# Weight sums in twos, and softmax steps ahead of weight blocks, in a two-layer encoder step

### Which function is being tuned?

```python
for l in range(DEPTH):
    z = x @ w_in[l]                       # queries, keys, values of four head groups, and a gate
    outs = (fox(...),                     # 4 heads, forget gates, causal
            band(...),                    # 4 heads, own chunk and 8 before, relative bias
            swa(rope(sq), rope(sk), ...), # 4 query heads on 2 key heads, rotary, sinks
            cross(mq, mem @ w_mem_kv[l])) # 4 heads into 256 memory tokens
    y = (concat(outs) * silu(gate)) @ w_out[l]
    x = layer_norm(ALPHA * x + y)
# each head: p = softmax(q k^T * scale + bias or mask);  out = p v
```

### Which lines change?

No computation is added or removed; the order of instructions on ScalarE and VectorE changes. VectorE makes s4 right after s1 and ahead of the low part of s1, in all pairs. In the first pair of a layer block a12 and both late sums are made ahead of work of the first head. In rotary heads score maxima, exponentials and scaling stand ahead of some weight blocks, and low keys and copies of probabilities ahead of the low part of s4. In memory heads the head output and the gate's tanh are taken ahead of a cast each. In the diff the hunks up to `exps(SWA, u + 1)` are ScalarE's, the rest are VectorE's.

```diff
@@ -1137,6 +1137,7 @@
                 act.wait_ge(zd, n + 5)
                 act.copy(split2(GA[:, :]), z2(1)).then_inc(zf[1], 1)
                 block_hi(l * SW_PAIRS, "s2")
+                block_hi(l * SW_PAIRS, "a12")
                 x_sum_hi(l, "t1")
                 x_sum_hi(l, "t4")
 
@@ -1160,8 +1161,8 @@
                 u, vu = l * HEADS + i, l * V_UNITS + i
                 take_probs(FOX if i < GH else BAND, u, vu)
                 take_v(vu)
-                block_hi(a, "a12")
                 if i:
+                    block_hi(a, "a12")
                     act.wait_ge(c_out, taken(a - 1, "c21"))
                 else:
                     act.wait_ge(zf[1], l * (LT // 2) + MEM_TILES // 2 + 3)
@@ -1230,11 +1231,11 @@
 
                 block_hi(a, "a12")
                 copy_product(a)
+                take_late(u - 1, l, at - 1)
                 block_hi(a, "s1")
-                take_late(u - 1, l, at - 1)
-                block_hi(a, "s4")
                 act.wait_ge(c_out, taken(a - 1, "c21"))
                 gate_tanh(u)
+                block_hi(a, "s4")
                 block_hi(a, "a22")
                 exps(MEM, u)
                 block_hi(a + 1, "a11")
@@ -1266,13 +1267,13 @@
                 k_hi(kl, TOK, SWA.cached)
                 block_hi(b, "a22")
                 block_hi(b + 1, "a11")
+                exps(SWA, u, range(2))
                 block_hi(b + 1, "s3")
-                exps(SWA, u, range(3))
+                exps(SWA, u, range(2, NT))
+                scale_probs(SWA, u)
                 block_hi(b + 1, "s2")
-                exps(SWA, u, range(3, NT))
 
                 block_hi(c, "a12")
-                scale_probs(SWA, u)
                 act.wait_ge(c_out, taken(b, "c21"))
                 gate_tanh(u)
                 copy_product(c)
@@ -1293,10 +1294,9 @@
                 copy_product(d)
                 block_hi(d, "s1")
                 block_hi(d, "s4")
-                exps(SWA, u + 1, range(2))
+                exps(SWA, u + 1)
                 if j == 0:
                     block_hi(d, "a22")
-                exps(SWA, u + 1, range(2, NT))
                 if j:
                     block_hi(d, "a22")
                     scale_probs(SWA, u + 1)
@@ -1739,16 +1739,20 @@
                 weight_sum(p, "s2")
                 invert_sums(u)
                 block_lo(p, "s2")
+                block_lo(p, "a12")
                 x_sum_low(l, "t1")
+                weight_sum(p, "s1")
+                weight_sum(p, "s4")
                 x_sum_low(l, "t4")
 
             def after_head(i, l, u, a, dst, done):
 
-                block_lo(a, "a12")
-                weight_sum(a, "s1")
+                if i:
+                    block_lo(a, "a12")
+                    weight_sum(a, "s1")
+                    weight_sum(a, "s4")
+                gate_early(u)
                 block_lo(a, "s1")
-                gate_early(u)
-                weight_sum(a, "s4")
                 block_lo(a, "s4")
                 gate_late(u, OS if i < GH else BD)
                 take_product(a, "u2")
@@ -1777,8 +1781,8 @@
                     .then_inc(q_low, 1)
                 block_lo(b, "a12")
                 weight_sum(b, "s1")
+                weight_sum(b, "s4")
                 block_lo(b, "s1")
-                weight_sum(b, "s4")
                 soft_in(g, u, l, i % GH, places=range(2))
                 block_lo(b, "s4")
                 soft_in(g, u, l, i % GH, places=range(2, NT))
@@ -1883,38 +1887,38 @@
                 rope(KT, r)
                 block_lo(b, "a12")
                 weight_sum(b, "s1")
+                weight_sum(b, "s4")
+                rope_query(GA, r + 1, u)
                 block_lo(b, "s1")
-                rope_query(GA, r + 1, u)
-                weight_sum(b, "s4")
                 if j:
                     gate_late(u - 1, BD)
+                k_lo(kl, TOK, SWA.cached)
                 block_lo(b, "s4")
-                k_lo(kl, TOK, SWA.cached)
                 dve.wait_ge(o_v, 16 * (vu + 1))
                 take_product(b, "u2")
                 take_product(b, "u3", GA)
                 take_product(b, "c11", VT)
                 block_lo(b, "a22")
                 weight_sum(c, "s3")
+                soft_in(SWA, u, l, j, 0, range(2))
                 block_lo(c, "a11")
                 take_product(b, "c22", GA)
                 take_product(b, "u4", VT)
-                soft_in(SWA, u, l, j, 0, range(2))
+                soft_in(SWA, u, l, j, 0, range(2, NT))
                 block_lo(c, "s3")
+                invert_sums(u)
                 take_product(b, "c12", VT)
-                soft_in(SWA, u, l, j, 0, range(2, NT))
+                weight_sum(c, "s2")
                 take_product(b, "c21", GA)
-                weight_sum(c, "s2")
-                invert_sums(u)
                 block_lo(c, "s2")
 
                 block_lo(c, "a12")
                 weight_sum(c, "s1")
+                weight_sum(c, "s4")
+                gate_early(u)
                 block_lo(c, "s1")
-                gate_early(u)
-                weight_sum(c, "s4")
+                take_probs(SWA, u, vu)
                 block_lo(c, "s4")
-                take_probs(SWA, u, vu)
                 dve.wait_ge(vt, vu + 1)
                 dve.wait_ge(o_v, 16 * (vu + 2))
                 take_product(c, "u2")
@@ -1935,17 +1939,16 @@
                 rope_query(VT, r + 2, u + 1)
                 block_lo(d, "a12")
                 weight_sum(d, "s1")
+                weight_sum(d, "s4")
                 block_lo(d, "s1")
-                soft_in(SWA, u + 1, l, j, 1, range(2))
-                weight_sum(d, "s4")
+                soft_in(SWA, u + 1, l, j, 1)
                 block_lo(d, "s4")
-                soft_in(SWA, u + 1, l, j, 1, range(2, NT))
                 gate_early(u + 1)
                 take_product(d, "u2")
                 take_product(d, "u3", GA)
+                invert_sums(u + 1)
                 take_product(d, "c11", VT)
                 if j:
-                    invert_sums(u + 1)
                     take_product(d, "c22", GA)
                     take_product(d, "u4", VT)
                     block_lo(d, "a22")
```

### What does the profiler show before the change?

The page is one execution under the profiler, slowest core; times in us unless marked ns, Lnnn a source line. Parts: engine busy times, 40 slices in busy tenths (PEclk is TensorE's granted clock), DMA queues, the critical chain, the costliest instruction groups (busy, mean ns, idle before and its releaser), DMA issues.

```text
span 1902.0 us, 36207 instructions
## 1 busy us (share of the span) xinstructions
PE 1846.8 (97%) x14704; PEld 1821.2 (96%) x14704; DVE 1485.1 (78%) x2085; ACT 965.3 (51%) x1583; POOL 162.5 (9%) x285
## 2 busy tenths in 40 slices
PE   7999999999999999999999999999999998999996
PEld 6999999999999999999999999999999998999996
DVE  6978887777788886787887777777778888867776
ACT  6455445545445446544573545455554454554444
POOL 0011110000000101000001111000000010100000
PEclk9999999999999999999999999999999999999998
DMA  8623333433323325655664233333332232545563
GB/s 304 225 81 125 123 120 125 125 114 124 103 91 106 110 93 212 220 200 206 219 222 154 77 121 115 118 118 113 109 110 80 95 119 94 181 155 202 198 215 135
DMA packets 71647, 273.83 MB, mean 144 GB/s; under 512 B 10136, under 2 KB 20000, under 8 KB 59184
## 3 DMA queue, kind: packets, MB, share of 16 engines
q1 hardware_dynamic: 44144, 202.12, 31.1%
q0 software_dynamic: 16928, 55.44, 8.7%
q10 hardware_dynamic: 10432, 14.29, 2.1%
HBM read 238.94 MB, written 35.50 MB: 144 GB/s over the span
## 4 chain that ended last, share of the span: by engine, by line
PE 80%; DVE 10%; ACT 5%; issue 4%; DMA 1%; SPq 0%; ACTq 0%; DVEq 0%
PE GB L725 39%; PE GB L637 19%; PE GB L579 8%; PE GB L952 3%; PE AB L708 3%; PE AB L666 3%; DVE WL L1686 2%; ACT WH L1096 2%; DMA WR<-in_wt 1%; PE GB L594 1%; PE AB L677 1%; DVE WR L1675 1%; DVE WR L1671 1%; DVE WR L1679 1%; ACT S L1043 1%
## 5 line engine op out<-in xcount | busy, mean ns | idle before, releaser
L1096 ACT CAST WH<-WR 128x1024 fp32r<-128x1024 f32 x322 | 336.1, 1046 | 479.7 <-DVE WR L1679 141.0
L1686 DVE TENSOR_TENSOR WL<-WR,WH 128x1024 fp32r<-128x1024 f32 x322 | 396.4, 1233 | 184.3 <-ACT WH L1096 182.8
L725 PE MATMUL GB<-XH,WH 128*128 128x272 f32 x1472 | 426.3, 290 | 1.5 <-DVE CS L1699 1.3
L725 PE MATMUL GB<-TLOW,WH 128*128 128x272 f32 x1472 | 424.3, 288 | 0.0
L725 PE MATMUL GB<-XH,WL 128*128 128x272 f32 x1472 | 423.4, 288 | 0.0
L725 PE MATMUL GB<-XL,WH 128*128 128x272 f32 x1472 | 421.0, 290 | 0.0
L725 PEld LDWEIGHTS GB<-XH,WH 128*128 128x128 f32 x1472 | 277.4, 188 | 2.8 <-issue 2.6
L725 PEld LDWEIGHTS GB<-XH,WL 128*128 128x128 f32 x1472 | 277.5, 189 | 0.0
L725 PEld LDWEIGHTS GB<-TLOW,WH 128*128 128x128 f32 x1472 | 277.5, 189 | 0.0
L1012 ACT CAST WH<-WR 128x2048 fp32r<-128x2048 f32 x92 | 175.6, 1908 | 197.7 <-PE GB L637 154.7
L725 PEld LDWEIGHTS GB<-XL,WH 128*128 128x128 f32 x1472 | 274.2, 188 | 0.4
(11 more groups left out here) (281 smaller groups left out, 2910.7 us busy)
## 6 DMA issues: line engine op xcount, KB each, us to landing
WR<-in_wt SPq DMA_DIRECT2D x92, 1024.0 KB, 4.8
WR<-in_wt SPq DMA_DIRECT2D x184, 512.0 KB, 4.2
XR<-out POOLq DMA_DIRECT2D x64, 136.0 KB, 2.7
out<-OY ACTq DMA_DIRECT2D x24, 272.0 KB, 2.2
o_rest<-BD POOLq DMA_DIRECT2D x20, 272.0 KB, 4.4
out<-OY ACTq DMA_DIRECT2D x8, 544.0 KB, 5.7
out<-KT POOLq DMA_DIRECT2D x16, 272.0 KB, 2.4
out<-VT POOLq DMA_DIRECT2D x16, 272.0 KB, 2.4
```

The lines of the kernel that those rows point to most:

```text
L725: mm = pe.matmul(out, w[:, k, :], x[:, k, :], start=(k == 0 and i == 0), stop=(k == KS - 1 and i == 2))
L1096: act.copy(weight_block(p, name)[0], weight_source(name)).then_inc(b_hi, 1)
L1686: dve.tensor_tensor(lo_part, weight_source(name), hi_part.bitcast(F32), ALU.subtract).then_inc(b_lo, 1)
```

### What were the times without the change?

| what | value |
|---|---|
| median of three runs | 1904.24 us |
| profiled execution | 1903.95 us, span 1902.0 us |
| TensorE matmuls busy | 1846.8 us, 97% |
| VectorE busy | 1485.1 us, 78% |
| ScalarE busy | 965.3 us, 51% |
| mean granted TensorE clock | 0.995 |
| the chain that ended last | TensorE 80%, VectorE 10%, ScalarE 5%, issue 4% |

### Faster or slower?

New time over old: 0.9879, so faster.

The changed kernel takes 1882.04 us (median of four, 1880.41 to 1882.28) against 1904.92 us for the kernel before (median of four): the ratio is 0.9879, 95% interval 0.9862 to 0.9896. The profiled execution took 1881.82 us.

The account below looks back on a forecast made before the run. TensorE was taken to bound the kernel, its matmuls filling 1,847 of 1,902 us. Gains of 12 + 2 + 2 us, less 2 to 3 of new waits, made 13 to 14 us: 1,891 us, range 1,884 to 1,899.

Parts of the forecast that it names:

- The step that failed: VectorE, behind s1's sum: the second sum, 1.2 us, fits the 1.17 us gap, so plain heads' low part comes no later.
- The wait for probabilities: TensorE, mostly ahead of a rotary pair's first-head transposes: a chain over 3 us shorter ends nearly all of 12.5 us.
- Head outputs ahead of a cast: Head outputs copied ahead of a 1 us cast should end TensorE's 0.6 us waits for BD, some 2 us.
- The sum itself: Of TensorE's 21.2 us of waits, 12 + 2 + 2 won, less 2 to 3 of new waits: 13 to 14 us.
- the 2 to 3 us of new waits: Rotary pairs: s1's low part behind the query's rotation costs about 1 us at four places; earlier low keys return about as much of 3.0.
- The case for slower: Gap missing in most pairs: s1's low part 1.2 us later in 46 pairs, a third exposed, about 1,908 us; slower, chance 0.05.

### Why the prediction fell short

The direction was right; the size was too small, 13 to 14 us for a measured 22.9 (ratio 0.9879, interval 0.9862 to 0.9896), and the cause was put in the wrong place.

**The main cause is the pairing of the late weight sums.** In the rotary stages VectorE stood idle 1.17 us after the weight sum s1 and again after s4, while ScalarE cast the sum's high part. With s4 made right behind s1 both gaps are filled: VectorE's waits for casts fell from 182.8 to 111.6 us in the whole kernel, and to 99.0 with the pairing alone. With the pairing alone the kernel took 1885.56 us against 1906.0, 20.4 us faster. In the rotary stages VectorE's chain is what releases TensorE, and there it pays: with the pairing in 12 of the 46 pairs, all in rotary stages, the kernel was already 14.2 us faster. In the plain heads behind a layer's first pair TensorE ran 338.9 us before and 338.8 after.

**The step that failed is the price of the pairing.** The prediction said: "The second sum, 1.2 us, fits into this gap, so in plain heads s1's low part should come no later." The gap was read rightly, and the pairing was then priced at nothing, in the rotary stages too: filling the gap was taken as harmless for TensorE, not as VectorE's time won. The 13 to 14 us were summed from the changes of order alone. All order changes without the pairing gave 11.1 us, and the pairing on top of them the other 11.8. VectorE's busy share, 78% over the kernel, hid that in the rotary stages its chain is as long as TensorE's: from 642.3 to 689.0 us VectorE worked 38.8 us and waited 8.3, which is the whole stage, and the chain that ended last runs over VectorE for 27 us of it and over TensorE's matmuls for 2. The Trainium skill (Perfetto Trace Analysis, Optimization Strategy) says that the most-contended engine can change between regimes of a kernel and that gaps on it are to be followed to the semaphore that ends them; this trace agrees on the gaps; by busy time alone TensorE was still ahead in that stage, 41.3 us of 46.7 against VectorE's 38.8.

**The wait for probabilities was taken to be won once its chain was shorter.** The prediction moved a cast and some VectorE operations out of that chain and expected the wait, and nearly all of its 12.5 us, to be gone. The waits for probabilities did go. But a wait that ends is a gain only if the releasing engine has nothing else to deliver late. With the softmax of the first rotary head moved alone, the four stalls of 2.8 us were gone and the kernel was 4.4 us slower (1910.42 against 1906.0): TensorE stood 3.2 us at each of four mixes instead, for VectorE's copies of V, so that its waits were as long in all as before (36.5 us against 37.0), and more time at the low clock followed. With the sums of the one pair behind it also in twos, those four waits were 3.3 us in all and the kernel was 13.4 us faster than before. Order and pairing overlap, 11.1 and 20.4 us alone, so no split of the 22.9 us into two parts adds up.

**Head outputs ahead of a cast did what was said.** The 2.5 us of waits for them are gone with the whole change and with the order alone, and stay, at 2.6 us, with the pairing alone.

**The sum itself left out terms.** It held that the change can win only the waits where it acts, 21.2 us. In rows 23.9 us of TensorE's waits ended where 16 were forecast, and 5.1 us of new ones came where 2 to 3 were. First, a stall costs more than its row: the four of 2.76 us cost 2.92 each by the shift of the same matmuls. Second, after one of them the granted clock was 0.50 for 3.4 us, which costs about 1.6 us and stands in no row of waits. Third, VectorE's products in each layer's first pair, 1.4 and 1.3 us of waits, were not in the forecast's sum; the pairing alone ends them, and so do the order changes alone. Fourth, the 2 to 3 us of new waits do not follow from the terms given, four of about 1 us less up to 3.0 us from the low keys.

**The new wait was foreseen in size, and its price was not.** The rotation of the query ahead of s1's low part did make TensorE wait, 2.5 us in all, at two places and not four. It was weighed against the low keys being early, but the two are not tied: the 3.0 us of waits for low keys ended with the pairing alone, and with the order alone 2.8 us of them remained. With the rotation back behind the low part the stall was gone, no wait for low keys came, and the kernel took 1876.38 us, ratio 0.9844 to the kernel before (0.9828 to 0.9861).

**The case for slower did not come.** The second sum took the place of idle time: in a plain pair near 265 us the low part of s1 starts 2.40 us after the start of its sum, and 2.39 before the change.

### What carries over to other kernels?

Before a wait of the busiest engine is priced, look at what its releaser delivers next: if the releaser runs behind over the whole stage, moving one result forward only moves the stall on. Idle time inside the releaser's chain (make, wait for the cast, subtract, make, wait again) is time of the critical path there, and two makes ahead of the two waits take it out without any work removed. Then check each reorder by itself, since one of a bundle can cost what another wins.

### What was not expected of the hardware?

A stall of TensorE can cost more than itself. Of twelve stalls of 2.7 to 3.2 us in four kernels of this case (four before; four with the softmax moved alone; two with the sums in twos everywhere and two with twos in the rotary stages), at eight the granted clock fell to about 0.50, in the last microsecond of the stall or within 2 us behind it, for 3.4 to 10.2 us; at the other four, three of 2.8 us and one of 3.2, it did not. In the windows of the kernel before, two stalls of the same 2.76 us part in this way (the stretch behind each; its length, busy time and count of PE, PEld, DVE, ACT and POOL, then granted clock, DMA share and GB/s):

```profile
543.40:546.80 3.40, 3.40 (x17) 3.40 (x16) 3.00 (x3) 0.28 (x2) 0.00 (x0) 0.50 0.24 70
```

```profile
677.90:682.00 4.10, 4.10 (x34) 3.88 (x35) 2.93 (x4) 1.80 (x3) 0.00 (x0) 1.00 0.00 0
```

No low stretch follows the shorter stalls (1.25 us and less) of the rotary stages in the changed kernel and in the one with the rotation put back. But length alone does not decide: near 34 us from the start every one of the eight traces has a stall of 1.7 to 2.2 us, and behind it the granted clock was 0.50 for 3.4 us in five of them, the kernel before and the changed one among these, and full in three. What decides stays open here. The Trainium skill (TensorE: Matmul & The Clock Gate, Part 1: The HAM clock gate) names two levels of the clock, 1.2 and 2.4 GHz; these rows agree, with 0.50 to 0.52 and 1.00 of full speed.
